# A hybrid decoder block: a value chunk second in the input projection, bias products first and the combine in mid-matrix in the expert blocks, the activation turned half by half

## The diff under test

- Input projection: IN_ORDER puts the first value chunk second. Each chunk number of q and k rises by one, the norm of the first q chunk is no longer taken between two steps of the turn table but at p = 5, and transposes follow at p = 6, 8, 10, 12. State tiles start at p = 5 instead of 4; p = 13 has two, behind the scores of head 0.
- Bias of the first expert matrix: each of its four column chunks n has a row group of its own (partition 32n) and the rows of the two experts lie side by side, double-buffered by odd and even block. Eight loads of 2 KB a block replace two of 8 KB. The bias products come first and start the accumulation.
- Expert block: both combines of the block before run in the middle of the first matrix (ahead of k = 4), and VectorE adds them before it reads the hidden values. The activation runs half by half; the first half is turned (transposed) behind the gather, the second half inside the second matrix, behind the first column half of m = 0.

```diff
@@ -58,7 +58,9 @@
...
-SSM_AT = {4 + j: j for j in range(NST)}
+IN_ORDER = [0, 5, 1, 2, 3, 4, 6, 7, 8, 9, 10]
+SSM_AT = {p: [p - 5] for p in range(5, 13)} | {13: [8, 9]} | {4 + j: [j] for j in range(10, NST)}
@@ -148,7 +150,7 @@
...
         b2_sb = tmp[0:E, 0:2, :, :].rearrange("p a b n -> p (a b n)")
-        b1_rows = mats
+        b1_rows = mats[:, :].rearrange("p (o x n) -> p o x n", o=2, x=2)
         big = tmp[0:1, :, :, :].rearrange("p a b n -> p (a b n)").rearrange("p (a b) -> p a b", a=MAX_EXTRA)
@@ -310,7 +312,7 @@
...
             if i < P_GLU:
-                return cut(w_in_d[0], i % 2, i // 2)
+                return cut(w_in_d[0], i % 2, IN_ORDER[i // 2])
             if i == P_GLU:
@@ -363,6 +365,13 @@
...
             return ring[:, w2_slot(odd, m, x) + half, :].rearrange("p (k n) -> p k n", k=2)
+        def b1_load(eng, es, odd):
+            for n in range(4):
+                for x in range(2):
+                    src = t["b_exp1"][0, bass.ds(es[x], 1), N * n:N * n + N]
+                    eng.dma_start(b1_rows[32 * n:32 * n + 1, odd, x, :], src).then_inc(b1_in, 16)
@@ -430,8 +439,7 @@
...
             sp.wait_ge(sout_ready, 1)
-            for x in range(2):
-                sp.dma_start(b1_rows[32 * x:32 * x + 1, :], t["b_exp1"][0, x:x + 1, :]).then_inc(b1_in, 16)
+            b1_load(sp, (0, 1), 0)
             sp.wait_ge(logit_ps, 1)
@@ -448,10 +456,8 @@
...
                         sp.wait_ge(w2_used, (i - 1) * W2P + kk % W2P + 1)
-                    if kk == 1:
-                        for x in range(2):
-                            sp.dma_start(b1_rows[32 * x:32 * x + 1, :],
-                                         t["b_exp1"][0, bass.ds(es[x], 1), :]).then_inc(b1_in, 16)
+                    if kk == 0:
+                        b1_load(sp, es, odd)
                     for x in range(2):
@@ -598,23 +604,24 @@
...
                     copy_t(uT[:, 2:4, :], y_bank[:, :].rearrange("p (c n) -> p c n", c=2))
-                elif c < 5:
-                    if c >= 2:
-                        act.wait_ge(qk_ss, c - 1)
+                elif c in (2, 3, 4, 5):
+                    n = c - 1
+                    if n >= 2:
+                        act.wait_ge(qk_ss, n - 1)
                     for tt in range(TT):
                         nc.scalar.activation(sq[:, tt, :], ps[:, tt, :], ACT.Square).then_inc(qk_sq, 1)
-                    act.wait_ge(qk_ss, c)
+                    act.wait_ge(qk_ss, n)
                     nc.scalar.activation(n_std, n_ss, ACT.Sqrt, bias=eps,
                                          scale=1.0 / 64).then_inc(qk_std, 1)
-                    dst, gain = (qT, QG) if c < 3 else (kT, KG)
+                    dst, gain = (qT, QG) if n < 3 else (kT, KG)
                     for r in range(2):
-                        h = 4 * ((c - 1) % 2) + 2 * r
-                        act.wait_ge(t_ps, 2 * c + r + 1)
+                        h = 4 * ((n - 1) % 2) + 2 * r
+                        act.wait_ge(t_ps, 2 * n + r + 1)
                         copy_t(dst[:, h:h + 2, :], (t_bank, y_bank)[r][:, :].rearrange("p (h n) -> p h n", h=2),
...
                     for tt in range(TT):
-                        nc.scalar.copy(v_tok[:, tt, N * (c - 5):N * (c - 5) + N], ps[:, tt, :]).then_inc(chunk_read, 1)
+                        nc.scalar.copy(v_tok[:, tt, N * (c // 6):N * (c // 6) + N], ps[:, tt, :]).then_inc(chunk_read, 1)
@@ -828,17 +835,17 @@
...
             dve.wait_ge(coef_ready, 1)
-            def norm_qk(c):
-                dve.wait_ge(qk_sq, 2 * c)
+            def norm_qk(n):
+                dve.wait_ge(qk_sq, 2 * n)
                 V.tensor_reduce(n_ss, sq.rearrange("p t (g d) -> p (t g) d", d=64), AX.X, ALU.add).then_inc(qk_ss, 1)
-                dve.wait_ge(qk_std, c)
+                dve.wait_ge(qk_std, n)
                 step(V.reciprocal(n_rs, n_std))
-                if c >= 2:
-                    dve.wait_ge(t_ps, 2 * c)
+                if n >= 2:
+                    dve.wait_ge(t_ps, 2 * n)
                 for tt in range(TT):
                     mul(qn[:, tt, :].rearrange("p (g d) -> p g d", d=64),
-                        chunk_bank(c)[:, tt, :].rearrange("p (g d) -> p g d", d=64),
+                        chunk_bank(n + 1)[:, tt, :].rearrange("p (g d) -> p g d", d=64),
                         n_rs[:, 8 * tt:8 * tt + 8].unsqueeze(2).to_broadcast([P, 8, 64])).then_inc(qk_n, 1)
@@ -862,9 +869,6 @@
...
                 tiles = NST if n < 64 else 4
-                if n == 64:
-                    norm_qk(1)
                 def wide(name):
@@ -924,8 +928,7 @@
...
-                if p in SSM_AT:
-                    j = SSM_AT[p]
+                for j in SSM_AT.get(p, []):
                     state_tile(j)
@@ -949,8 +952,8 @@
...
                     maxima(0)
-                if p % 2 and 2 <= p // 2 <= 4:
-                    norm_qk(p // 2)
+                if p in (5, 7, 9, 11):
+                    norm_qk(p // 2 - 1)
                 ssm_slot(p)
@@ -1116,6 +1119,9 @@
...
+                if not first:
+                    add_block(i - 1, 1, 0)
+                    add_block(i - 1, 0, 1)
                 for b in range(2):
@@ -1125,22 +1131,16 @@
...
                     V.tensor_scalar(ua, hid[:, :, :, 1], 7.0, -7.0, ALU.min, ALU.max).then_inc(hid_read, 1)
-                for b in range(2):
                     cols = slice(N * b, N * b + N)
...
                                            ALU.mult).then_inc(um_ready, 1)
-                for b in range(2):
-                    cols = slice(N * b, N * b + N)
                     dve.wait_ge(um_ready, 2 * i + b + 1)
...
                     take_x(i + 1)
-                if not first:
-                    add_block(i - 1, 1, 0)
-                    add_block(i - 1, 0, 1)
@@ -1240,20 +1240,20 @@
...
                 if i % 2 == 0:
-                    if c == 2:
-                        pe.wait_ge(chunk_read, 2)
-                    elif c in (3, 4, 5, 6):
-                        pe.wait_ge(qk_n, 2 * (c - 2))
+                    if c in (2, 3):
+                        pe.wait_ge(chunk_read, 2 * (c - 1))
+                    elif c in (4, 5, 6):
+                        pe.wait_ge(qk_n, 2 * (c - 3))
                     elif c > 6:
...
-            def transposes(c):
-                pe.wait_ge(qk_n, 2 * c)
+            def transposes(n):
+                pe.wait_ge(qk_n, 2 * n)
                 for r in range(2):
-                    pe.wait_ge(t_read, 2 * c + r - 1)
+                    pe.wait_ge(t_read, 2 * n + r - 1)
                     for hh in range(2):
@@ -1323,11 +1322,11 @@
...
                         ins.then_inc(t_ps, 1)
-                if p % 2 == 0 and 2 <= p // 2 <= 5:
-                    transposes(p // 2 - 1)
+                if p in (6, 8, 10, 12):
+                    transposes(p // 2 - 2)
+                if p == 13:
+                    scores(0)
                 ssm_slot(p)
-                if p == 12:
-                    scores(0)
@@ -1489,50 +1488,39 @@
...
                 halves = [slice(0, SLOT), slice(SLOT, 2 * SLOT)]
+                pe.wait_ge(b1_in, (i + 1) * 128)
+                for n in range(4):
+                    row = slice(32 * n, 32 * n + 1)
+                    for x, h in enumerate(halves):
+                        T.matmul(hid[n][h, :], ones[row, 0:SLOT], b1_rows[row, odd, x, :], start=True, stop=False,
+                                 tile_position=(32 * n, SLOT * x))
                 for k in range(W1P):
-                    if k == (W1P // 2 if later else W1P - 1):
-                        pe.wait_ge(b1_in, (i + 1) * 32)
-                        for n in range(4):
-                            for x, h in enumerate(halves):
-                                row = slice(32 * x, 32 * x + 1)
-                                T.matmul(hid[n][h, :], ones[row, 0:SLOT], b1_rows[row, N * n:N * n + N], start=False, stop=False,
-                                         tile_position=(32 * x, SLOT * x))
                     if k == W1P // 2:
                         pe.wait_ge(xT_ready, 2 * i + 2)
+                        if not first:
+                            combine(i - 1, 1)
+                            combine(i - 1, 0)
                     if k % 2 == 0:
...
                             ins = T.matmul(hid[n][h, :], xT[:, k, h], w1_piece(i, k, x, odd)[:, N * n:N * n + N],
-                                           start=(k == 0), stop=(k == W1P - 1))
+                                           start=False, stop=(k == W1P - 1))
                         if k == W1P - 1 and n == 1:
...
                 if not last:
-                    if later:
-                        pe.wait_ge(added, 2 * i)
+                    pe.wait_ge(added, 2 * i + 2)
                     gather(i + 1)
-                if not first:
-                    combine(i - 1, 1)
-                for b in range(2):
-                    pe.wait_ge(act_ready, 2 * i + b + 1)
```

(26 more changed lines are left out.)

## The computation

```
h = rms_norm(x, norm1_gain)
u_ssm, q, k, v, g_ssm, g_attn = split(h @ w_in)      # 512, 1024, 1024, 1024, 1024, 1024 columns
y = s5_ssm(u_ssm, ...)                               # 32 groups x 64 states, complex scan over 256 tokens
z = gelu(y); ssm_out = z * sigmoid(z @ w_glu + b_glu)
attn_out = diff_attention(q, k, v, ...)              # q and k normed per 64 columns, v not
merged = sigmoid(g_ssm) * (ssm_out @ w_proj_ssm) + sigmoid(g_attn) * (attn_out @ w_proj_attn)
x = x + merged @ w_out                               # x is (256, 1024)
h2 = rms_norm(x, norm2_gain)
# mixture of experts: top 4 of 32, weights w1 (1024, 2048), w2 (1024, 1024) per expert
def expert(xb):
    h = xb @ w1 + b1
    gate = minimum(h[..., ::2], 7.0); up = clip(h[..., 1::2], -7.0, 7.0)
    return ((up + 1.0) * gate * sigmoid(1.702 * gate)) @ w2 + b2
out = x + sum of gate_weight * expert(h2 of the chosen tokens)
```

## The kernel as it stood

| | |
|---|---|
| time, median of 3 | 1291.38 us (1291.34 to 1293.78) |
| the profiled execution | 1298.2 us, its span 1296.4 us |
| PE (TensorE matmul) busy | 1223.0 us, 94% |
| PEld (TensorE weight load) | 503.1 us, 39% |
| DVE (VectorE) | 393.4 us, 30% |
| ACT (ScalarE) | 142.1 us, 11% |
| POOL (GpSimd) | 55.9 us, 4% |
| DMA | 440.99 MB, mean 340 GB/s |

### Profiler output for the unedited kernel

One profiled execution on the slowest core, in us unless ns is written; L12 is line 12 of the kernel. 1 busy time (PEld: TensorE's weight loads), 2 busy tenths in 40 slices (PEclk: granted clock), 3 DMA queues, 4 the chain that ended last, 5 costly groups with the idle time before them and its releaser, 6 DMA issues.

```text
span 1296.4 us, 13140 instructions
## 1 busy us (share of the span) xinstructions
PE 1223.0 (94%) x5111; PEld 503.1 (39%) x5111; DVE 393.4 (30%) x898; ACT 142.1 (11%) x326; POOL 55.9 (4%) x62
## 2 busy tenths in 40 slices
PE   7869999999899999999998989998898999998997
PEld 4424444544533434343342424342342434242422
DVE  6996677611315203031130303030220203030203
ACT  2101133510200001010000000010000000010101
POOL 5660000000000000000000000000000000000000
PEclk9969999999789899998999989999999899999979
DMA  9413332695278999999999999999999999999991
GB/s 292 130 58 98 100 98 96 231 354 197 98 302 355 427 426 428 429 428 429 428 429 429 428 428 429 428 429 429 428 429 429 429 429 429 429 429 429 429 427 61
DMA packets 49151, 440.99 MB, mean 340 GB/s; under 512 B 4917, under 2 KB 5122, under 8 KB 22978
## 3 DMA queue, kind: packets, MB, share of 16 engines
q1 hardware_dynamic: 47770, 439.77, 82.3%
q0 software_dynamic: 592, 0.67, 0.3%
q10 hardware_dynamic: 760, 0.15, 0.1%
HBM read 439.54 MB, written 1.05 MB: 340 GB/s over the span
## 4 chain that ended last, share of the span: by engine, by line
PE 67%; DMA 23%; DVE 7%; ACT 1%; issue 1%; SPq 1%; DVEq 0%; ACTq 0%
PE bank L1506 25%; DMA ring<-in_w_exp 23%; PE pair L1544 13%; PE bank L1236 9%; PE pair L1236 3%; PE bank L1498 3%; PE t_bank L1457 2%; PE y_bank L1457 2%; PE pair L1476 1%; PE bank L1272 1%; PE bank L1285 1%; PE bank L1523 1%; PE t_bank L1476 1%; PE y_bank L1476 1%; DVE small L747 1%
## 5 line engine op out<-in xcount | busy, mean ns | idle before, releaser
L1506 PE MATMUL bank<-ring,zT 128*64 128x512 f32 x2032 | 485.7, 633 | 31.9 <-DMA ring<-in_w_exp 31.9
L1506 PEld LDWEIGHTS bank<-ring,zT 128*64 128x64 f32 x2032 | 151.7, 146 | 366.9 <-issue 315.5
L1126 DVE TENSOR_SCALAR uu<-bank 128x512 f32<-128x512 f32 x32 | 22.1, 691 | 706.3 <-PE bank L1506 706.3
L1544 PE MATMUL pair<-ring,sg 128*64 128x512 f32 x1016 | 223.3, 594 | 0.0
L1544 PEld LDWEIGHTS pair<-ring,sg 128*64 128x64 f32 x1016 | 72.1, 137 | 146.7 <-issue 146.7
L1236 PE MATMUL bank<-ring,hT 128*128 128x512 f32 x288 | 129.0, 601 | 0.0
L704 ACT ACTIVATE sg<-uu 128x512 f32<-128x512 f32 x32 | 20.2, 630 | 576.7 <-DVE uu L1126 576.7
L1236 PEld LDWEIGHTS bank<-ring,hT 128*128 128x128 f32 x288 | 53.9, 192 | 67.1 <-issue 67.0
L1498 PE MATMUL bank<-mats,ones 1*64 1x512 f32 x256 | 64.9, 648 | 0.0
L1236 PE MATMUL pair<-ring,hT 128*128 128x512 f32 x128 | 60.4, 628 | 0.0
L718 ACT COPY sg<-pair 128x512 f32<-128x512 f32 x32 | 18.8, 586 | 206.1 <-PE pair L1544 206.1
(11 more groups left out here) (309 smaller groups left out, 814.9 us busy)
## 6 DMA issues: line engine op xcount, KB each, us to landing
ring<-in_w_exp SPq DMA_DIRECT2D x180, 2048.0 KB, 24.7
ring<-in_w_in SPq DMA_DIRECT2D x22, 1024.0 KB, 5.2
ring<-in_w_exp SPq DMA_DIRECT2D x21, 1024.0 KB, 7.5
ring<-in_w_proj_attn SPq DMA_DIRECT2D x4, 1024.0 KB, 9.5
ring<-in_w_out SPq DMA_DIRECT2D x4, 1024.0 KB, 5.4
ring<-in_w_proj_ssm SPq DMA_DIRECT2D x2, 1024.0 KB, 8.3
x_acc<-in_x SPq DMA_DIRECT2D x1, 1024.0 KB, 5.0
ring<-in_w_glu SPq DMA_DIRECT2D x1, 1024.0 KB, 5.2
```

Source lines behind the costliest of these rows:

```text
L1126: V.tensor_scalar(ga, hid[:, :, :, 0], 7.0, None, ALU.min).then_inc(g_ready, 1)
L1506: ins = T.matmul(hid[n][h, :], xT[:, k, h], w1_piece(i, k, x, odd)[:, N * n:N * n + N], start=(k == 0), stop=(k == W1P - 1))
L1544: ins = T.matmul(ps_y[h, c, :], actT[:, f, h], w_, start=(f == 0), stop=(f == KT - 1))
```

## Forecast, written ahead of the run

Two stages were taken to bound the kernel: the front, with TensorE idle beside a busy VectorE, and the expert blocks' weight stream. 1291.4 - 12 - 3 - 4 = 1272.4 us, 8 in 10 between 1264 and 1284.

## Timing with the edit

Run time stayed within half a per cent, down by 0.39%.

The changed kernel took 1287.65 us (median of 6, 1286.32 to 1288.66) beside 1292.58 us for the kernel before on the same chips: a ratio of 0.9961, 95% interval 0.9947 to 0.9975. It is 5.0 us faster, where 19 us had been forecast.

The account below looks back on a forecast made before the run.

Parts of the forecast that it names:

- TensorE work taken out of a middle block buys nothing: Middle expert blocks: the weight stream sets their pace (DMA share 1.01 at 428 GB/s), so less TensorE work there gains nothing.
- The front: Input projection: a value chunk before the first query chunk fills nearly all of 15 us TensorE idle; 12 us gained, inherited later.
- The 3 us: Input projection: about 3 us taken off the idle won, for the slot that now holds two state tiles.
- The start of the stream: First expert block: bias first on four row groups and activation not holding up the second matrix release weight slots earlier, 3 us.
- Small bias loads hold up a stream without slack: Expert blocks, rival: eight 2 KB loads for two of 8 KB cost 2 us a block, 30 us, giving 1302 us; slower 0.06.
- The tail: Behind the last weights: 4.50 us of mid-block bias gone, 1.28 us wait and transposes shrink to one half's; about 4 us.

## Review

### Why the prediction was right in direction and wrong in size

**Main cause.** In the expert blocks the time is set by the stream of expert weights, and within it by one of the 16 DMA engines, the one that carries the bias rows beside its share of the weights. What the change gains in the input projection, 6.6 us by the first expert block, passes through that stream to the end. What it takes off TensorE in the middle blocks does not, and its eight bias loads a block make that engine slower, 3.7 us over 15 blocks. So 5.0 us are left where 19 had been forecast. Three runs show it: with the input projection's part alone the kernel took 1281.2 us (ratio 0.9916), with the expert blocks' part alone 1295.0 us (1.0007), and with the whole change but the same bias rows spread over four DMA engines 1279.4 us (0.9879), against 0.9961 for the change. The first of these is the least firm: its executions fall into four near 1281 us and three from 1288.6 to 1291.8, and its trace, of one of the longer ones, ends 6.6 us ahead of the kernel before and not the 10.9 us of the ratio.

**TensorE work taken out of a middle block buys nothing: right.** Between 562 and 1200 us TensorE is busy for 573.6 us after the change and 609.3 before, at 428 GB/s in both; over the kernel its waits for weights ahead of the first matrix doubled from 31.9 to 66.3 us.

**The front, forecast -12 us: right in kind, measured -7.7 us at its end and -6.6 at the first expert block.** The forecast took nearly all of the 15 us of idle, less 3 us for the slot with two state tiles. The idle was won: one of the two waits (7.26 us) shrank to 0.75, the other (7.69 us) is still 6.92 but comes with one more chunk done, and at the ninth piece TensorE was 18.6 us ahead of the kernel before. The 3 us were the mis-sized term. The state tiles had begun one piece later and had to be caught up; ahead of the products of the slot with two tiles the lead was 17.6 us, and two pieces on it was 8.6 (165.49 against 174.05 us). That is 9 us in place of 3: the second tile's own products, an idle of 3.2 us for VectorE behind them, and products at half clock. With one tile to a slot throughout, TensorE waited 4.6 us for the last tile instead, and the kernel took 1288.5 us, no different. The first long products of the gated projections start at 251.97 us instead of 259.70, and 1.1 us more goes at half clock in the router (16 products in 3.41 us, 2.32 before). The size is not exact: these projections start between 249.2 and 253.4 us in four traces with this front, and between 259.0 and 260.2 in three with the old one.

**The start of the stream, forecast -3 us: about -2.** The bias and both combines now stand ahead of the slices that free the first slots, and SyncE issues eight bias loads in 3.17 us ahead of the weights. So the first weights of block 1 are asked for at 374.07 us, 1.8 us later than before, in spite of the earlier start, behind ten microseconds (365 to 375) with a DMA share of 0.30 and 0.01. What helped is the end of the block: between 385 and 405 us the DMA share is 1.0, where it fell as low as 0.41 before. At block 5 the lead is 7.6 us; with the 0.25 us lost in each block up to there it would be 8.8, which is 2.2 over the 6.6 us of the front. The expert blocks' part alone agrees: 0.9 us ahead at block 5, and 2.2 without that loss.

**Small bias loads hold up a stream without slack: named as the strongest way to the other side, and it should have been in the sum.** It was given as 2 us a block and put at nothing in the forecast. Measured it is 0.25: a block takes 59.60 us with eight packets of 2 KB and 59.35 with two of 8 KB, and 58.99 with the eight on four engines. Over 15 blocks the change pays 3.7 us, and bias rows on one engine altogether cost 9 us. The kernel before paid too: without its bias loads behind the first block it took 1283.3 us (ratio 0.9925), at 58.73 us a block. The bias rows travel whole, in packets of 2 KB (8 KB before), and one engine works on alone for 7 to 8 us at the end, in both kernels; with the rows spread, or without the loads, none does. The Trainium skill (DMA: Bandwidth & Descriptors, Why a DMA increments its semaphore by 16 and not by 1) says that a DMA issued from SyncE runs on the largest number of engines up to 16 that divides the slowest dimension larger than one of both sides, and on the lowest-numbered ones, and that software can split a row in one partition so that it is spread. The traces agree as far as the number goes: these rows were not split, and one engine carried them; with a slowest dimension of four none is left alone. Which engine it is they do not tell.

**The tail, forecast -4 us: about -1.** The bias products of the last block (4.50 us) were counted as saved, but they stood where TensorE waits for weights anyway. In the kernel before without its later bias loads, whose last block ran at full clock, TensorE did the bias products in mid-block and still waited 1.93 us for the last two slices. From there to the end took 37.5 us (1243.86 to 1281.4), and 36.9 in the changed kernel (1249.95 to 1286.8; 36.2 with the expert blocks' part alone). The profiled execution of the kernel before does not serve here: its last block ran partly at half clock (32 products in 9.87 us, 7.09 after the change), and it lay 5.6 us over its median. The new limit is the last weights on the busy engine, which TensorE waits for at 1269.54 us, about 10 us after the other engines have stopped.

**The sum.** Forecast 12 + 3 + 4 = 19 us, measured 5.0 us (3.2 to 6.9 by the interval). By the traces: 6.6 from the front, 2.2 at the stream's start, about 1 in the tail, less 3.7 for the bias packets, makes 6. As single profiled executions differ by more than what is left over, this is an account and not a separate proof.

### What to carry to other kernels

When DMA is at full rate, ask how the work divides over the DMA engines, not only how many bytes there are: a small load to one partition is paid by one engine, and a stream cut evenly over 16 engines went at that engine's pace here. A trickle of about one sixteenth of the rate behind the last full-rate stretch (29 GB/s behind 428) gave it away; load such rows with a DMA whose outer dimension spans several partitions, or once for all. In such a stage do not add TensorE savings to a sum; only what moves the stream's issues, the pace of its slowest engine or its last landing counts, and a product or a small load put ahead of the slot-freeing work moves the first issue the wrong way.

### What the runs showed of the hardware

- Eight packets of 2 KB a block on one engine take it 59.60 - 58.99 = 0.61 us more than two, 0.10 us each, near the 0.084 us that the trace has for such a packet, beside 0.61 us for one of 16 KB. Eight more a block cost 1.5 us, 0.19 us each, though a packet of 2 KB took only 0.097 us on average in that trace; why is open.
- The bias products (eight, two instructions each, of one row by 512 columns) took 3.65 us on two row groups where the clock was full (up to 4.93 where part of them ran at half clock), and 1.11 us on four row groups, less than a third, as in the last block of the kernel with the expert blocks' part alone:

```profile
1224.08 1.11 PE L1497 MATMUL bank<-mats,ones 1*64 1x512 f32 x16
```

The Trainium skill (TensorEngine Tiling (Array Packing), Available Configurations) lists eight tiles of 32 rows by 64 columns, which is how the eight products of a block lie; this row agrees that they run side by side, as 16 instructions in 1.11 us are 0.07 us each, where one of 512 columns with 128 rows takes 0.22 (32 in 7.09 us).
